# RWKV-7 tiles of a hybrid decoder step: query products by block-diagonal queries, first-level products by 32x32 transposes on VectorE

## The chip, the cores and the metric

The kernel runs on one core of one Trainium2 chip. The metric is the device time of one execution in microseconds. Lower is better.

## The reference, cut to what matters

The program is one inference step of a small hybrid trunk: an even layer (differential attention beside RWKV-7 time mixing, then a dense feed-forward part) and an odd layer (gMLP, then eight experts), for 256 prompt tokens and 8 sequences of 8 sample tokens. The change touches only the RWKV-7 recurrence: 8 heads, each with a 64x64 state.

```python
def step(s, inp):
    r_t, w_t, k_t, v_t, kk_t, a_t = inp
    sa = jnp.einsum('nhvk,nhk->nhv', s, kk_t)
    s = (s * w_t[:, :, None, :] - sa[..., None] * (kk_t * a_t)[:, :, None, :]
         + v_t[..., None] * k_t[:, :, None, :])
    return s, jnp.einsum('nhvk,nhk->nhv', s, r_t)
```

## The kernel before, in words

The recurrence is computed in chunks of 32 tokens (`RC`), four chunks side by side in a tile of 128 columns. There are three tiles (`TILES`): tiles 0 and 1 hold the prompt, tile 2 the sample tokens (16 columns for each sequence, so eight half chunks). Heads lie two to a partition block: pair k (0 to 3), half h (0 or 1), so a "block" is (k, chunk c) and everything small is done for 16 blocks and 2 halves. Each of these small products is a matmul of a 32-row or 64-row corner of the array, in fp32, which the trace shows as two TensorE records (and two weight loads).

For each tile `rtile_tensor`, `rtile_vector` and `rtile_scalar` run in step, each with its own semaphore count (`P_.at`, `D_.at`, `A_.at`). In the order of TensorE:

- First products (`first_products`): 32 matmuls "q" (L1619, queries against `b`, banks 4 and 5), 32 "b" and 32 "k" (L1623, each against `r` and queries side by side). VectorE masks "q" and "b" into `PM[0]` and `PM[1]` (`inverse_start_vector`, L1448 and L1450): a strictly triangular 32x32 matrix and its transpose.
- Levels (`level`, L1645): the inverse of one plus a triangular matrix by repeated squaring. Level 1 makes the square and the square's transpose (64 matmuls), which VectorE copies back (L1467); level 2 makes 64 matmuls, level 4 makes 64 (32 in tile 2), level 8 makes 32 (none in tile 2).
- Between them, transposes by 128x128 matmuls (`turn_tensor`, L1600, four to a call, one record each), the 32 products of L1679, and the wide products (`wide`, L1653), after which VectorE writes `UW` (L1503, L1506).
- Query products: for each half h, pair k and chunk c three matmuls of 32 rows by 64 by 32 columns (L1710, L1713, L1715): 96 in a tile. VectorE then writes `RW` (L1510) and ScalarE `Y0` (L1585).
- `pair_products` (L1739, L1741, L1743): 96 matmuls in a prompt tile, 192 in tile 2, of which 96 before the next step.
- `mod_sums` (L353), a piece of unrelated weight work put there to fill waiting: 32 matmuls against streamed weights. SyncE loads four of these weights (1 MB each) as the slots come free.
- The chain of the states: for each chunk `state_change` (L1750, 8 matmuls), VectorE's add (L1543), `state_outputs` (L1760, 8 matmuls). In prompt tiles the first products of the next tile stand after chunks 1, 2 and 3 ("q", "b", "k").

The order on each engine is written by hand; nothing is scheduled by a planner. The TensorE instructions of this part are straight code.

Of the kernel before, what the change touches and what calls it, by code (L numbers as in the profile page):

```python
# [187 lines left out]
def program(nc, ctx, a, o):  # L188
# [1181 lines left out]
    def tile_steps(part):  # L1370
        pe = both("l1", "l2", "l4") + ["x"]
        pe += both("s6") if part else both("l8", "s6", "s7", "s8")
        pe += ["yr", "wc0", "wc1"] + (["as0", "wc2", "as1", "wc3"] if part else ["as0", "as1"])
        pe += ["as2", "as3"] if part else ["as2", "as3", "y"]
        dve = both("c1") + ["m"] + both("g2") + ["nq"] + both("g4")
        dve += ([] if part else both("g8")) + both("uw") + ["rw"] + [f"s{n}" for n in range(4)] + ["yt"]
        act = ["tokv", "xq", "xv", "tokb"] + (["masked"] if part else both("z", "e"))
        act += ["y0"] + [f"ac{p}" for p in range(len(PAIRS[part]))]
        return pe, dve, act
    r_pe, r_dve, r_act = sem("rtile_pe"), sem("rtile_dve"), sem("rtile_act")  # L1380
    r_first, r_masked = sem("rtile_first_products"), sem("rtile_masked")
# [9 lines left out]
    def inside(bank, n):  # L1391
        return ps[:, bank, 0:4 * n * RC].rearrange("p (k x s) -> p k x s", x=n, s=RC)

    own_q = ps[:, 4:6, 0:P].rearrange("p h (k s) -> p h k s", s=RC)
    with_rq = ps[:, 0:4, P:3 * P].rearrange("p b (k x s) -> p b k x s", x=2, s=RC)

    def heads4(m, h):
# [46 lines left out]

    def inverse_start_vector(dve, t):
        part = TILES[t][0]
        dve.wait_ge(r_first, 3 * t + 1)
        nc.vector.tensor_tensor(PM[:, :, 0, :].rearrange(HEADS, k=4), own_q, mask4("low16"), ALU.mult)  # L1448
        dve.wait_ge(r_first, 3 * t + 2)
        nc.vector.tensor_tensor(PM[:, :, 1, :].rearrange(HEADS, k=4), with_rq[:, 0:2, :, 1, :],  # L1450
                                mask4("up16"), ALU.mult).then_inc(r_masked, 1)

    def rtile_vector(dve, t):
        part = TILES[t][0]
# [9 lines left out]
        dve.drain()  # L1464
        for h in range(2):
            dve.wait_ge(r_pe, P_.at(f"l1{h}"))
            nc.vector.tensor_copy(heads4(PM, h)[:, :, 0:2, :], inside(4 + h, 2)).then_inc(r_dve, 1)  # L1467
        if t:
            mod_vector(dve, MOD_TILE[t - 1] + 2, 6)
        dve.wait_ge(r_first, 3 * t + 3)  # L1470
        nc.vector.tensor_tensor(MT.rearrange(HEADS, k=4), with_rq[:, 2:4, :, 1, :],
                                mask4("up16" if part else "up32"), ALU.mult).then_inc(r_dve, 1)
        for h in range(2):
# [25 lines left out]
        for h in range(2):  # L1499
# [4 lines left out]
            else:  # L1504
# [1 line left out]
                nc.vector.tensor_tensor(out, heads4(Z, h).rearrange("p k t -> p (k t)"), ps[:, h, :],  # L1506
                                        ALU.add).then_inc(r_dve, 1)
        dve.wait_ge(r_pe, P_.at("yr"))
        split = "p j (c t) -> p j c t"
        nc.vector.tensor_tensor(RW.rearrange(split, c=4), stR.rearrange(split, c=4),  # L1510
                                ps[:, 4:8, P:2 * P].rearrange("p c (k t) -> p k c t", t=RC), ALU.add
                                ).then_inc(r_dve, 1)
        if t + 1 < len(TILES):
            dve.drain()
            scaled_r_vector(dve, t + 1)
# [36 lines left out]
    def rtile_scalar(act, t):  # L1552
        part = TILES[t][0]
        D_, A_, P_ = rdve[t], ract[t], rpe[t]
        act.wait_ge(r_turn, 4 * t + 1)
        nc.scalar.activation(tokV, ps[:, 7, :], ACT.Copy).then_inc(r_act, 1)
        act.wait_ge(r_turn, 4 * t + 2)
        nc.scalar.activation(X[:, :, 64:P].rearrange("p (h k) v -> p k h v", h=2),
                             ps[:, 6, :].rearrange("p (k h v) -> p k h v", h=2, v=64), ACT.Copy
                             ).then_inc(r_act, 1)  # L1560
        if t + 1 < len(TILES):
            act.wait_ge(r_prod, t + 1)
            exps_scalar(t + 1)
        act.wait_ge(r_pe, P_.at("x"))
        nc.scalar.activation(X[:, :, 0:64], ps[:, 7, :].rearrange("p (g v) -> p g v", v=64), ACT.Copy
                             ).then_inc(r_act, 1)
        act.wait_ge(r_turn, 4 * t + 3)
        nc.scalar.activation(tokK, ps[:, 2, :], ACT.Copy)
        act.wait_ge(r_turn, 4 * t + 4)
        nc.scalar.activation(tokB, ps[:, 3, :], ACT.Copy).then_inc(r_act, 1)  # L1570
        if part:
            act.drain()
            for dst, tok in ((tokBm, tokB), (tokKm, tokK)):
                for x in range(2):
                    last = nc.scalar.activation(dst[x], tok, ACT.Identity,
                                                scale=cst["evenodd"][:, x:x + 1])
            last.then_inc(r_act, 1)
        else:
# [6 lines left out]
        nc.scalar.activation(Y0.rearrange("p j (c t) -> p j c t", c=4),  # L1585
                             ps[:, 4:8, 0:P].rearrange("p c (k t) -> p k c t", t=RC), ACT.Copy
                             ).then_inc(r_act, 1)
# [15 lines left out]
    BLOCKS = [(k, slice(RC * c, RC * c + RC), c) for k in range(4) for c in range(4)]  # L1603

    def first_products(pe, t, which):
        if which == "q":
# [7 lines left out]
        for k, r, c in BLOCKS:  # L1614
            cols = slice(RC * c, RC * c + RC)
            for h in range(2):
                hh = slice(64 * h, 64 * h + 64)
                if which == "q":
                    last = nc.tensor.matmul(ps[r, 4 + h, RC * k:RC * k + RC], stQ[hh, k, cols],  # L1619
                                            stB[hh, k, cols], start=True, stop=True)  # L1620
                    continue
# [7 lines left out]
    def rtile_tensor(pe, t):  # L1629
# [26 lines left out]

        pe.wait_ge(r_masked, t + 1)
        for h in range(2):
            level(h, 2, ((1, 0, 1, 0), (0, 1, 2, 1)))
        if end is not None:  # L1660
            mod_turn(pe, end + 2, 6)
        for h in range(2):
# [34 lines left out]
        for h in range(0 if part else 2):  # L1697
            pe.wait_ge(r_act, A_.at(f"e{h}"))
            wide(h, 0, G, EZ)
        for h in range(2):  # L1700
            pe.wait_ge(r_dve, D_.at(f"uw{h}"))
            hh = slice(64 * h, 64 * h + 64)
            for k in range(4):
                g = 4 * h + k
                for n in range(3):
                    for c in range(4):
                        r = slice(RC * c, RC * c + RC)
                        y = ps[hh, 4 + c, RC * k:RC * k + RC]
                        if n == 0:
                            mm_(y, tokV[r, k * P + 64 * h:k * P + 64 * h + 64], NT[r, g, :],  # L1710
                                start=True, stop=False)
                        elif n == 1:
                            mm_(y, UW[r, g, 0:64], QT[r, g, :], start=False, stop=True)  # L1713
                        else:
                            last = mm_(ps[hh, 4 + c, P + RC * k:P + RC * k + RC], UW[r, g, 64:P],  # L1715
                                       QT[r, g, :], start=True, stop=True)
        last.then_inc(r_pe, 1)

        def pair_products(p):
# [60 lines left out]
        for cc in range(0 if part else 4):  # L1780
# [5 lines left out]
            last = state_outputs(cc, S_)  # L1786
            if cc == 3:
                last.then_inc(r_pe, 1)
            if cc:
                first_products(pe, t + 1, "qbk"[cc - 1])  # L1790


    po = {n: sem("rwkv_post_" + n) for n in ("rk", "rk_sum", "bonus", "g", "g_read", "mean", "cent",
# [81 lines left out]

    def rwkv_tensor(pe):
        rwkv_prep_tensor(pe)
        for which in "qbk":
            first_products(pe, 0, which)
        for t in range(3):  # L1880
            rtile_tensor(pe, t)
# [1174 lines left out]
```

## Time and profile before

| what | us |
|---|---|
| median of 3 runs | 1533.62 (1532.96 to 1535.38) |
| profiled execution: span from first to last instruction | 1534.7 |
| TensorE busy / weight loads | 1378.1 / 1228.0 |
| VectorE busy | 921.7 |
| ScalarE busy | 633.7 |
| GpSimd busy | 151.3 |
| three RWKV tiles, first product to last state | 320.8 to 483 of the span |

For the profiled execution only its span is given; no other time of it is. The span is 1.1 us above the median of the runs and inside their range. Busy time of TensorE counts overlapping matmuls once.

### The profile page before, as it was taken

To read this page: it belongs to the slowest core of one execution; us is meant where nothing else is said; L and a number is where in the kernel's file an instruction comes from. 1 tells how busy PE (TensorE), PEld (TensorE's weight loads), DVE (VectorE), ACT (ScalarE), POOL (GpSimd) and SP (SyncE) were. 2 spreads that over 40 slices of the span, in tenths; PEclk is the share of its full clock that TensorE was granted. 3 is DMA by queue.
4 is the path that set the end of the run, shared out by engine and by line. 5 is a ranking of instruction groups with operands and counts; after the bars stand their busy time and mean duration, and the time that the engine had idled before them with its cause. 6 is when DMAs were issued, how large, how long until landed. Compare 5 with 4: busy or idle time off the path is not lost.

```text
span 1534.7 us, 31354 instructions
## 1 busy us (share of the span) xinstructions
PE 1378.1 (90%) x13001; PEld 1228.0 (80%) x13001; DVE 921.7 (60%) x1201; ACT 633.7 (41%) x694; POOL 151.3 (10%) x116
## 2 busy tenths in 40 slices
PE   5799799667787889999989989978999999999996
PEld 3688554355676679999979989967999999999996
DVE  0565734452424355453655586675788788788886
ACT  1444223320221133233222153344767767767762
POOL 0000034000000000001642030530000000000000
PEclk9899989866867989999989999997999999999996
DMA  7566699514124435444435342435788887888882
GB/s 266 209 235 232 227 385 394 203 71 187 53 94 156 148 136 193 138 158 162 149 108 189 135 127 83 164 125 184 292 315 298 308 324 294 308 310 303 303 300 106
DMA packets 48996, 321.27 MB, mean 209 GB/s; under 512 B 6064, under 2 KB 6208, under 8 KB 19904
## 3 DMA queue, kind: packets, MB, share of 16 engines
q1 hardware_dynamic: 41760, 292.32, 52.4%
q0 software_dynamic: 7136, 27.47, 4.8%
q8 instruction: 80, 1.31, 0.3%
q14 instruction: 20, 0.16, 0.0%
HBM read 315.38 MB, written 4.39 MB: 208 GB/s over the span
## 4 chain that ended last, share of the span: by engine, by line
PE 72%; issue 11%; DVE 7%; DMA 4%; ACT 4%; POOL 1%; DVEq 1%; SPq 0%; POOLq 0%; ACTq 0%
PE ps L341 35%; PE ps L2514 4%; PE ps L2515 4%; PE ps L2516 4%; PE ps L353 2%; PE ps L2465 2%; PE ps L503 2%; PE ps L1645 1%; PE ps L735 1%; ACT wexp L330 1%; DMA ring<-in_w_mod 1%; PE ps L1653 1%; PE ps L1074 1%; PE ps L1750 1%; DVE hT L2645 1%
## 5 line engine op out<-in xcount | busy, mean ns | idle before, releaser
L2434 DVE TENSOR_TENSOR wexp<-ring,wexp 128x2816 fp32r<-128x2816 f32 x98 | 302.9, 3091 | 66.2 <-ACT wexp L330 66.0
L330 ACT ACTIVATE wexp<-ring 128x2816 fp32r<-128x2816 f32 x98 | 250.2, 2553 | 25.9 <-PE ps L2516 25.2
L341 PE MATMUL ps<-hx_hi,wsplit 128*128 128x320 f32 x1088 | 252.0, 315 | 5.4 <-DVE hx_lo L686 2.6
L341 PEld LDWEIGHTS ps<-hx_hi,wsplit 128*128 128x128 f32 x1088 | 186.2, 190 | 14.3 <-issue 9.6
L2514 PE MATMUL ps<-wexp,xg_hi 128*128 128x352 f32 x512 | 168.5, 329 | 2.7 <-DVE xg_lo L2650 2.7
L341 PE MATMUL ps<-hx_lo,wsplit 128*128 128x320 f32 x544 | 169.5, 312 | 0.0
L330 ACT ACTIVATE wsplit<-ring 128x2048 fp32r<-128x2048 f32 (+1 forms) x60 | 119.7, 1995 | 120.0 <-PE ps L341 69.7
L2515 PE MATMUL ps<-wexp,xg_hi 128*128 128x352 f32 x512 | 165.0, 322 | 0.0
L2516 PE MATMUL ps<-wexp,xg_lo 128*128 128x352 f32 x512 | 164.9, 322 | 0.0
L341 PE MATMUL ps<-wexp,he_hi 128*128 128x256 f32 x704 | 128.6, 285 | 0.0
L320 POOL TENSOR_TENSOR wsplit<-ring,wsplit 128x2048 fp32r<-128x2048 f32 (+1 forms) x16 | 85.0, 5313 | 347.4 <-ACT wsplit L330 347.4
L341 PEld LDWEIGHTS ps<-wexp,he_hi 128*128 128x128 f32 x704 | 109.5, 192 | 0.0
L341 PEld LDWEIGHTS ps<-hx_lo,wsplit 128*128 128x128 f32 x544 | 103.8, 191 | 0.0
L341 PE MATMUL ps<-wexp,he_lo 128*128 128x256 f32 x352 | 99.6, 283 | 0.0
L2514 PEld LDWEIGHTS ps<-wexp,xg_hi 128*128 128x128 f32 x512 | 96.9, 189 | 3.1 <-issue 3.0
L2515 PEld LDWEIGHTS ps<-wexp,xg_hi 128*128 128x128 f32 x512 | 97.1, 190 | 0.0
L2516 PEld LDWEIGHTS ps<-wexp,xg_lo 128*128 128x128 f32 x512 | 96.8, 189 | 0.0
L341 PE MATMUL ps<-hid_hi,wsplit 128*128 128x320 f32 x352 | 77.7, 309 | 2.2 <-issue 2.2
L341 PE MATMUL ps<-wsplit,gx_hi 128*128 128x256 f32 (+1 forms) x384 | 70.3, 286 | 7.1 <-DVE gx_lo L686 5.8
L581 DVE TENSOR_TENSOR arena<-arena 128x320 f32<-128x320 f32 x18 | 62.8, 3489 | 21.3 <-ACT arena L608 21.3
L353 PE MATMUL ps<-ring,cT 128*32 128x256 f32 x768 | 56.9, 447 | 12.7 <-issue 5.1
L341 PEld LDWEIGHTS ps<-wexp,he_lo 128*128 128x128 f32 x352 | 67.4, 192 | 0.0
(408 smaller groups left out, 2516.4 us busy)
## 6 DMA issues: line engine op xcount, KB each, us to landing
ring<-in_exp_w SPq DMA_DIRECT2D x100, 1408.0 KB, 6.8
ring<-in_w_mod SPq DMA_DIRECT2D x48, 1024.0 KB, 7.7
ring<-in_ffn_gu SPq DMA_DIRECT2D x22, 1024.0 KB, 4.9
arena<-in_cache_k SPq DMA_DIRECT2D x64, 256.0 KB, 5.8
arena<-in_cache_v POOLq DMA_DIRECT2D x64, 256.0 KB, 5.7
ring<-in_w_in_o SPq DMA_DIRECT2D x16, 1024.0 KB, 4.9
ring<-in_w_in_e SPq DMA_DIRECT2D x13, 1024.0 KB, 5.4
ring<-in_ffn_down SPq DMA_DIRECT2D x8, 1408.0 KB, 6.0
```

Source lines behind the costliest of these rows:

```text
L320: eng.tensor_tensor(lo, slot_view(g0, k, kt, n), hi.bitcast(F32), ALU.subtract).then_inc(lo_ready, 1)
L330: return nc.scalar.activation(out, in_, ACT.Copy)
L341: mm = nc.tensor.matmul(out, u, v, start=first and p == 0, stop=last and p == 2)
L353: mm = nc.tensor.matmul(ps[32 * c:32 * c + 32, bank, 0:2 * P], cT[:, 2 * k + q, :], w[:, q, 256 * c:256 * c + 256], start=k + q == 0, stop ...
L503: mm = nc.tensor.matmul(ps[:, pbank(G_OUT_E, c) + t, 0:T], w[:, q, t * P:t * P + P], mixT[:, q, :], start=q == 0, stop=q == KT - 1)
L581: nc.vector.tensor_tensor(nm.total, nm.total, nm.sq[:, m - 1, :], ALU.add).then_inc(total_tile, 1)
L735: mm = nc.tensor.matmul(ps[:, nm.bank + b, 0:1], nm.sq[:, m, c:c + P], ones[:, 0:1], start=m == 0, stop=m == KT - 1)
L2434: eng.tensor_tensor(lo, ring[:, expert_slot(j), :], hi.bitcast(F32), ALU.subtract).then_inc(lo_exp, 1)
L2465: mm = nc.tensor.matmul(ps[:, 6 + a, :], Psel[0:rows, n, :], h2[0:rows, n, cols], start=n == 0 and h2 is h2_hi, stop=n == 2 and h2 is h2_lo)
L2514: nc.tensor.matmul(out, xg_hi[:, q, :], hi[:, q, :], start=q == 0, stop=False)
L2515: nc.tensor.matmul(out, xg_hi[:, q, :], lo[:, q, :], start=False, stop=False)
L2516: mm = nc.tensor.matmul(out, xg_lo[:, q, :], hi[:, q, :], start=False, stop=q == KT - 1)
```

## The change

Two edits in the RWKV tiles, the same for all three.

First-level products. The 32 "q" matmuls go. `PM[1]` is masked from the "b" products as before, and `PM[0]` is its 32x32 block transpose, made on VectorE (8x32 columns on 128 partitions) after a drain. Of level 1 only the square is multiplied (32 matmuls instead of 64); its transpose is made on VectorE for each half (4x32 columns) after the copy and a drain. The remaining first products of the next tile stand after chunks 1 and 2.

Query products. A buffer `QB` (16 slots of 128 columns) is cleared once by GpSimd. In each tile ScalarE copies the masked queries into its diagonal 32x32 blocks, with four activations. The 96 matmuls become 24 of 128 rows by 64 by 128 columns, accumulated in banks 4 and 5: 8 with `tokV` ahead of the waits for `UW`, 16 with `UW` behind them. ScalarE's `exps_scalar` of the next tile moves behind the copy of the L1679 products; `RW` and `Y0` are read with plain strides.

```diff
@@ rwkv_loads
+        pool.wait_ge(sa_pe[1].sem, sa_pe[1].at("O", NB // 2 - 1))
+        nc.gpsimd.memset(QB[:, :, :], 0.0).then_inc(r_zero, 1)
@@ inverse_start_vector
-        dve.wait_ge(r_first, 3 * t + 1)
-        nc.vector.tensor_tensor(PM[:, :, 0, :].rearrange(HEADS, k=4), own_q, mask4("low16"), ALU.mult)
-        dve.wait_ge(r_first, 3 * t + 2)
+        dve.wait_ge(r_first, 2 * t + 1)
         nc.vector.tensor_tensor(PM[:, :, 1, :].rearrange(HEADS, k=4), with_rq[:, 0:2, :, 1, :],
-                                mask4("up16"), ALU.mult).then_inc(r_masked, 1)
+                                mask4("up16"), ALU.mult)
+        dve.drain()
+        nc.vector.transpose(PM[:, :, 0, :], PM[:, :, 1, :]).then_inc(r_masked, 1)
@@ rtile_vector
-            nc.vector.tensor_copy(heads4(PM, h)[:, :, 0:2, :], inside(4 + h, 2)).then_inc(r_dve, 1)
+            m = heads4(PM, h)
+            nc.vector.tensor_copy(m[:, :, 0, :], inside(4 + h, 1)[:, :, 0, :])
+            dve.drain()
+            nc.vector.transpose(m[:, :, 1, :], m[:, :, 0, :]).then_inc(r_dve, 1)
...
-        nc.vector.tensor_tensor(RW.rearrange(split, c=4), stR.rearrange(split, c=4),
-                                ps[:, 4:8, P:2 * P].rearrange("p c (k t) -> p k c t", t=RC), ALU.add
-                                ).then_inc(r_dve, 1)
+        nc.vector.tensor_tensor(RW, stR, y_rw[:, :, 1, :], ALU.add).then_inc(r_dve, 1)
@@ rtile_scalar
+        act.wait_ge(r_dve, D_.at("nq"))
+        act.wait_ge(r_zero, 1)
+        for c in range(4):
+            r = slice(RC * c, RC * c + RC)
+            last = nc.scalar.activation(QB[r, :, r], QN[r, :, :], ACT.Copy)
+        last.then_inc(r_act, 1)
+        act.wait_ge(r_pe, P_.at("x"))
+        nc.scalar.activation(X[:, :, 0:64], ps[:, 7, :].rearrange("p (g v) -> p g v", v=64), ACT.Copy
+                             ).then_inc(r_act, 1)
         if t + 1 < len(TILES):
             act.wait_ge(r_prod, t + 1)
             exps_scalar(t + 1)
-        act.wait_ge(r_pe, P_.at("x"))
-        nc.scalar.activation(X[:, :, 0:64], ...
@@ rtile_tensor
-            level(h, 2, ((1, 0, 1, 0), (0, 1, 2, 1)))
+            level(h, 1, ((1, 0, 1, 0),))
...
+        pe.wait_ge(r_act, A_.at("qb"))
+        for k in range(4):
+            for h in range(2):
+                mm_(y_rw[64 * h:64 * h + 64, k, 0, :], tokV[:, k * P + 64 * h:k * P + 64 * h + 64],
+                    QB[:, 8 + 4 * h + k, :], start=k % 2 == 0, stop=False)
         for h in range(2):
             pe.wait_ge(r_dve, D_.at(f"uw{h}"))
             for k in range(4):
                 g = 4 * h + k
-                ... (12 matmuls of 32 rows for each k)
+                mm_(y_rw[64 * h:64 * h + 64, k, 0, :], UW[:, g, 0:64], QB[:, g, :], start=False, stop=False)
+                last = mm_(y_rw[64 * h:64 * h + 64, k, 1, :], UW[:, g, 64:P], QB[:, g, :], start=False,
+                           stop=k % 2 == 1)
@@ end of rtile_tensor
-            if cc:
-                first_products(pe, t + 1, "qbk"[cc - 1])
+            if cc in (1, 2):
+                first_products(pe, t + 1, "bk"[cc - 1])
```

## Rows read from the trace of the kernel before

**Rows 1.** The page: its chain by engine.

```profile
PE 72%; issue 11%; DVE 7%; DMA 4%; ACT 4%; POOL 1%; DVEq 1%; SPq 0%; POOLq 0%; ACTq 0%
```

**Rows 2.** Stretches of tiles 0 and 2: us, busy (instructions), clock, DMA share, GB/s.

```profile
320.80:362.60 41.80, 30.50 (x1296) 27.57 (x1296) 13.78 (x32) 8.44 (x14) 0.00 (x0) 0.70 0.28 104
...
429.30:454.00 24.70, 21.87 (x856) 19.65 (x858) 8.40 (x25) 7.01 (x11) 0.00 (x0) 0.64 0.02 5
```

**Rows 3.** TensorE's timeline, tile 0: start, us, line, records [idle before, what ended it].

```profile
324.25 0.97 PE L1623 MATMUL ps<-arena 64*32 64x64 f32 x49 [1.89 <-issue]
...
327.98 2.46 PE L1645 MATMUL ps<-arena 32*32 32x32 f32 x128 [1.54 <-issue]
...
331.71 1.27 PE L1645 MATMUL ps<-arena 32*32 32x64 f32 x49 [1.27 <-issue]
...
339.05 0.69 PE L1645 MATMUL ps<-arena 32*32 32x32 f32 x58 [1.11 <-issue]
```

**Rows 4.** DMA queues, 320 to 480 us: packets, MB, share.

```profile
q8 instruction: 36, 0.59, 1.5%
```

**Rows 5.** TensorE's timeline: the first records after two longer stops.

```profile
349.93 0.40 PE L1653 MATMUL ps<-arena 32*32 32x128 f32 x2 [3.34 <-issue]
...
376.45 0.87 PE L1623 MATMUL ps<-arena 64*32 64x64 f32 x37 [3.16 <-issue]
```

**Rows 6.** Stretches of 2 us around the first longer stop and a rise.

```profile
336.00:338.00 2.00, 1.94 (x126) 1.83 (x118) 0.92 (x4) 1.10 (x4) 0.00 (x0) 0.71 0.03 8
...
346.00:348.00 2.00, 0.58 (x22) 0.31 (x10) 0.43 (x1) 0.00 (x0) 0.00 (x0) 1.00 1.04 373
```

**Rows 7.** Query products, then pair products: tile 0 apart, tile 1 together, tile 2 apart.

```profile
350.30:356.30 6.00, 4.35 (x189) 4.22 (x188) 0.69 (x1) 0.00 (x0) 0.00 (x0) 0.54 0.38 158
356.30:362.70 6.40, 5.93 (x214) 5.62 (x214) 2.23 (x4) 1.62 (x2) 0.00 (x0) 0.50 0.01 3
...
402.90:413.50 10.60, 7.66 (x392) 7.14 (x392) 3.14 (x6) 1.62 (x2) 0.00 (x0) 0.78 0.02 5
...
443.30:447.40 4.10, 3.49 (x210) 3.38 (x209) 0.71 (x2) 1.27 (x3) 0.00 (x0) 0.87 0.02 4
447.40:454.00 6.60, 5.35 (x190) 5.04 (x187) 2.06 (x3) 1.62 (x2) 0.00 (x0) 0.50 0.02 5
```

**Rows 8.** TensorE's timeline: transposes at the low and the full clock.

```profile
332.91 1.97 PE L1600 MATMUL ps<-consts,arena 128*128 128x128 f32 x8
...
396.39 1.09 PE L1600 MATMUL ps<-consts,arena 128*128 128x128 f32 x8
```

**Rows 9.** TensorE's groups by form: line, shapes, records, busy us, mean ns.

```profile
L1091 PE MATMUL ps<-arena 128*64 128x512 f32 x128 | 30.9, 627 | 0.0
```

**Rows 10.** VectorE's timeline between tiles 0 and 1, and TensorE's restart.

```profile
378.42 0.42 DVE L1543 TENSOR_TENSOR arena<-arena,ps 128x256 f32<-128x256 f32 x1 [4.45 <-PE ps L1750]
378.93 0.42 DVE L1448 TENSOR_TENSOR arena<-ps,consts 128x256 f32<-128x256 f32 x1
...
380.66 1.91 PE L1645 MATMUL ps<-arena 32*32 32x32 f32 x122
```

**Rows 11.** VectorE's timeline: a small copy, and the slowest operation per column.

```profile
304.21 2.15 DVE L1335 RECIPROCAL arena<-arena 128x320 f32<-128x320 f32 x1
...
390.22 0.29 DVE L1489 COPY arena<-ps 128x128 f32<-128x128 f32 x1 [0.48 <-PE ps L1645]
```

**Rows 12.** ScalarE in tile 2, and its copy of 512 columns on 8 partitions.

```profile
438.03 0.60 ACT L1558 ACTIVATE arena<-ps 128x512 f32<-128x512 f32 x1 [0.26 <-PE ps L1600]
...
440.29 0.60 ACT L1565 ACTIVATE arena<-ps 128x512 f32<-128x512 f32 x1 [1.66 <-PE ps L1679]
...
L1126 ACT ACTIVATE arena<-ps 8x512 f32<-8x512 f32 x8 | 4.7, 586 | 22.6 <-PE ps L1080 22.6
```

**Rows 13.** GpSimd: a memset of 2560 columns; the timeline where the new one lands.

```profile
L2456 POOL MEMSET hT<- 128x2560 f32 x1 | 2.2, 2232 | 12.7 <-PE ps L2282 12.7
...
285.24 1.06 PE L1100 MATMUL ps<-consts,arena 128*128 128x8 f32 x8 [0.80 <-DVE arena L1061]
```

More of the change, by code:

```diff
@@ L1205, in program @@
     pends = [aR.take(4, 4), aR.take(4, 4), aR.take(4, NB)]
+    QB = aR.take(16, P)
     tokBm, tokKm = ([v[:, 4 * x:4 * x + 4, :].rearrange("p k t -> p (k t)") for x in range(2)]
@@ L1376, in tile_steps @@
         dve += ([] if part else both("g8")) + both("uw") + ["rw"] + [f"s{n}" for n in range(4)] + ["yt"]
-        act = ["tokv", "xq", "xv", "tokb"] + (["masked"] if part else both("z", "e"))
+        act = ["tokv", "xq", "qb", "xv", "tokb"] + (["masked"] if part else both("z", "e"))
         act += ["y0"] + [f"ac{p}" for p in range(len(PAIRS[part]))]
@@ L1381, in program @@
     r_first, r_masked = sem("rtile_first_products"), sem("rtile_masked")
+    r_zero = sem("rtile_diagonals_cleared")
     r_turn, r_prod, r_exps = sem("rtile_turned"), sem("rtile_products"), sem("rtile_exponentials")
@@ L1392, in inside @@
         return ps[:, bank, 0:4 * n * RC].rearrange("p (k x s) -> p k x s", x=n, s=RC)
-    own_q = ps[:, 4:6, 0:P].rearrange("p h (k s) -> p h k s", s=RC)
+    y_rw = ps[:, 4:6, :].rearrange("p b (k x t) -> p (b k) x t", x=2, t=P)
     with_rq = ps[:, 0:4, P:3 * P].rearrange("p b (k x s) -> p b k x s", x=2, s=RC)
@@ L1466, in rtile_vector @@
             dve.wait_ge(r_pe, P_.at(f"l1{h}"))
-            nc.vector.tensor_copy(heads4(PM, h)[:, :, 0:2, :], inside(4 + h, 2)).then_inc(r_dve, 1)
+            m = heads4(PM, h)
+            nc.vector.tensor_copy(m[:, :, 0, :], inside(4 + h, 1)[:, :, 0, :])
+            dve.drain()
+            nc.vector.transpose(m[:, :, 1, :], m[:, :, 0, :]).then_inc(r_dve, 1)
         if t:
             mod_vector(dve, MOD_TILE[t - 1] + 2, 6)
-        dve.wait_ge(r_first, 3 * t + 3)
+        dve.wait_ge(r_first, 2 * t + 2)
         nc.vector.tensor_tensor(MT.rearrange(HEADS, k=4), with_rq[:, 2:4, :, 1, :],
@@ L1508, in rtile_vector @@
         dve.wait_ge(r_pe, P_.at("yr"))
-        split = "p j (c t) -> p j c t"
-        nc.vector.tensor_tensor(RW.rearrange(split, c=4), stR.rearrange(split, c=4),
-                                ps[:, 4:8, P:2 * P].rearrange("p c (k t) -> p k c t", t=RC), ALU.add
-                                ).then_inc(r_dve, 1)
+        nc.vector.tensor_tensor(RW, stR, y_rw[:, :, 1, :], ALU.add).then_inc(r_dve, 1)
         if t + 1 < len(TILES):
@@ L1563, in rtile_scalar @@
             exps_scalar(t + 1)
-        act.wait_ge(r_pe, P_.at("x"))
-        nc.scalar.activation(X[:, :, 0:64], ps[:, 7, :].rearrange("p (g v) -> p g v", v=64), ACT.Copy
-                             ).then_inc(r_act, 1)
         act.wait_ge(r_turn, 4 * t + 3)
@@ L1584, in rtile_scalar @@
         act.wait_ge(r_dve, D_.at("rw"))
-        nc.scalar.activation(Y0.rearrange("p j (c t) -> p j c t", c=4),
-                             ps[:, 4:8, 0:P].rearrange("p c (k t) -> p k c t", t=RC), ACT.Copy
-                             ).then_inc(r_act, 1)
+        nc.scalar.activation(Y0, y_rw[:, :, 0, :], ACT.Copy).then_inc(r_act, 1)
         for p in range(len(PAIRS[part])):
@@ L1605, in first_products @@
     def first_products(pe, t, which):
-        if which == "q":
+        if which == "b":
             pe.wait_ge(r_prod, t + 1)
@@ L1617, in first_products @@
                 hh = slice(64 * h, 64 * h + 64)
[L1618 to L1621, printed above, removed]
                 lhsT, bank = (stB, h) if which == "b" else (stK, 2 + h)
@@ L1699, in rtile_tensor @@
             wide(h, 0, G, EZ)
+        pe.wait_ge(r_act, A_.at("qb"))
[3 more added lines that the diff above has]
+                    QB[:, 8 + 4 * h + k, :], start=k % 2 == 0, stop=False)
         for h in range(2):
             pe.wait_ge(r_dve, D_.at(f"uw{h}"))
-            hh = slice(64 * h, 64 * h + 64)
             for k in range(4):
                 g = 4 * h + k
[L1705 to L1716, printed above, removed]
+                mm_(y_rw[64 * h:64 * h + 64, k, 0, :], UW[:, g, 0:64], QB[:, g, :], start=False, stop=False)
+                last = mm_(y_rw[64 * h:64 * h + 64, k, 1, :], UW[:, g, 64:P], QB[:, g, :], start=False,
+                           stop=k % 2 == 1)
         last.then_inc(r_pe, 1)
@@ L1877, in rwkv_tensor @@
         rwkv_prep_tensor(pe)
-        for which in "qbk":
+        for which in "bk":
             first_products(pe, 0, which)
```

## The prediction

> **What bounds the kernel now.** Four views, in this order.
>
> The page's chain first: TensorE holds 72% of the path and "issue", time in which it waits for nothing that the profile shows, 11% [rows 1]. The part changed lies on that path from 320.8 to 483 us.
>
> Then the stretches by tile. In tile 0 up to `mod_sums` TensorE is busy 30.50 of 41.80 us, VectorE 13.78, ScalarE 8.44; in tile 2 up to the same point 21.87 of 24.70, 8.40 and 7.01 [rows 2]. No engine is full. TensorE's timeline shows what the rest is: it stops in the middle of a run of like matmuls, for 1.1 to 1.9 us, and starts again at 324.25, 327.98 and 331.71: 3.73 us apart both times, with 128 records from one start to the next [rows 3]. A record comes with one weight load, so that is 256 instructions. The queue that carries instructions moved 36 packets of 0.59/36 MB = 16 KB in the 160 us [rows 4]. I read this as follows: TensorE's code arrives in blocks of 256 instructions, one in about 3.7 us, 29 ns for each record. The busy sums fit: tile 0 runs 1296 records, 10.1 blocks, 37.5 us of its 41.80; tile 2 runs 856, 6.7 blocks, 24.7 us of its 24.70 [rows 2]. The small matmuls themselves are quicker (128 in 2.46 us at 327.98, at the low clock [rows 3]). So the path here is set by how many instructions TensorE has, and a removed record is worth 29 ns, if its place doesn't fill with a wait.
>
> Third, longer stops of 3.34 and 3.16 us come in stretches in which the DMA engines are full with the 1 MB weights (share 1.04 in 346 to 348) [rows 5, 6]. There are four, one after level 8 of tile 0 and one with each `mod_sums`. Their triggers stay, so I leave them as they are.
>
> Fourth, the clock. It is 1.00 or 0.50 (2.4 or 1.2 GHz), 0.71 in a stretch that has both [rows 6]. The query products ran at a mean of 0.54 in tile 0 and 0.87 in tile 2; tile 1 has 0.78 with its pair products [rows 7].
>
> **The change part by part.** Removed in each tile: 32 "q" and 32 level-1 matmuls, 128 records; 96 query matmuls for 24, 192 records for 48. In all 816 records, 6.4 blocks, 23.8 us if every one lay in code-bound time. They do not:
>
> 1. First products and level 1 of tile 0. 128 records are one whole block, and nothing between 320.8 and 331.7 but code holds TensorE up. One block goes: -3.7 us. Bounds: 0 if VectorE's longer way to level 2 fills it, -3.7.
>
> 2. Level 1 of tiles 1 and 2. 64 records each, 64 x 29 ns = 1.85 us: -3.7 together. VectorE now makes copy, drain, transpose instead of one copy of 0.42 us. The trace has no transpose. A copy of 128 columns took 0.29 us, the dearest operation per column, RECIPROCAL, 2.15 us for 320, 0.86 for 128 [rows 11]. Bounds of a transpose of 128 columns 0.2 and 0.9; I take 0.3, by the copy, as data only pass through, with 0.1 for the drain (two dependent adds start 0.51 us apart, 0.42 of it work [rows 10]). `c1` of the first half then comes 0.3 us later after its matmuls than before (0.29 + 0.1 + 0.3 for 0.42), while TensorE still has the second half of level 1. Bounds -4.4 and -1.
>
> 3. The passage from tile to tile. "q" stood after chunk 1, "k" after chunk 3; now nothing stands after chunk 3. From VectorE's last state add (378.42) the new order is: mask 0.51 us later (378.93), 0.42, drain 0.1, transpose of 256 columns 0.4, ready at about 379.9. Before, level 1 started at 380.66, behind "k" [rows 10]. So -0.8 in tile 1; at tile 2 the same count gives -0.3: -1.1 together. Bounds: 0 and -3 (all 128 "q" records by code). With a transpose of 1.7 us (RECIPROCAL's rate) it is +1 for each tile.
>
> 4. Query and pair products. Before: 12.4 us (350.3 to 362.7), 10.6 and 10.7, 33.7 in all [rows 7]. After: the rate of a record of 128 columns is 1.09/8 = 0.136 us at the full clock and 1.97/8 = 0.246 at the low one, with overlap at the ends taken off 0.128 and 0.238 [rows 8]. Eight `tokV` matmuls alternate between the halves, and such column halves run side by side: L1091 took 30.9/128 = 0.241 us a record of 512 columns where one lasts 0.6 [rows 9]. So 16 records count as 8. The 16 `UW` matmuls of one half follow each other in the same columns: 32 records. Together 40 x 0.128 = 5.1 us at full, 40 x 0.238 = 9.5 at low. That is as long as before or longer; but in 5 us only 96 instructions go, the next block comes in meanwhile, and the 192 pair records run at their own rate: 5.93/214 = 28 ns at the low clock, 5.3 us [rows 7]; at full I take the 3.49/210 = 17 ns of tile 2's query products, 3.3 us [rows 7]. Full throughout: 8.4 us a tile. Low throughout: 14.8. I take tile 0 as the hard one (the clock fell just as they began; 7.0 for query products, between the two, and 5.3): 12.3; tiles 1 and 2 at 5.1 + 4.3 (the mean of 3.3 and 5.3): 9.4 each. Sum 31.1: -2.6. Bounds -8.5 and +10.7.
>
> 5. ScalarE. Four activations of 512 columns; eight partitions with 512 took 0.586 us, so few partitions don't help: 2.4 us a tile [rows 12]. They wait for `nq` and stand ahead of the copy that the wide products need. ScalarE was idle there, 1.66 us in tile 2 [rows 12]; in tiles 0 and 1 level 4 has 64 matmuls, twice as many as in tile 2, to pass meanwhile, and I count nothing. In tile 2 the copy started 440.29 - 438.03 = 2.26 us after the one ahead; now 0.60 + 2.4 = 3.0 at least: +0.7. Bounds 0 and +2.5. The exponentials move behind it and still end before the turned `stKd` is there.
>
> 6. GpSimd's memset: 2048 columns, 2.2 x 2048/2560 = 1.8 us [rows 13]. It is free to run from the end of the sample attention, and its first reader is ScalarE in tile 0, behind the whole preparation: 0. `RW` and `Y0` read the same number of columns: 0.
>
> Sum: -3.7 - 3.7 - 1.1 - 2.6 + 0.7 = -10.4 us. 1534.7 - 10.4 = 1524.3 us of span; the median lies 1.1 us below the span (no more of the profiled execution's time is given), so **1523 us**.
>
> **A rule against it.** The reading of code as the bound comes from rows 3 and 4: 128 records, 3.73 us, again and again. The Trainium skill (Runtime: NRT & Kernel Launch, Instruction fetch mechanics) says otherwise: TensorE has room for 2048 instructions, blocks of 256 are fetched ahead, and fetching is hidden behind the rate of issue. The trace agrees on the size of the block and disagrees on the hiding. By that rule the sum would be that of rival C.
>
> **The rivals.**
>
> A. The clock stays up. Behind more large matmuls the stops that precede each fall are fewer. Part 4 gives -8.5 for -2.6, and `mod_sums` gains up to 1: -17.3, about 1516. For it: tile 2's products had 0.87 [rows 7]. Against: stops by the full DMA engines stay [rows 5], and in the pair products of tiles 0 and 2 the clock was 0.50 for 6 us on end [rows 7].
>
> B. VectorE's transposes are slow. At RECIPROCAL's rate each 128 columns cost 0.9 us and 256 cost 1.7: part 3 becomes +2, part 2 falls to -2, part 1 to -2.5: -2.2, about 1531. Against: VectorE is busy in 8.40 of 24.70 us [rows 2]; but these stand in the chain.
>
> C. Code doesn't bind, the stops are something else that stays. Then only execution counts: 64 records at 19 ns (2.46/128 [rows 3]) go, 1.2 us, twice in tile 0 and once in the others, where "q" covers a wait: -4.8; the query products of tile 2 ran at 17 ns a record [rows 7], 3.2 us for 192, against 5.1 now: 3 x 1.9, +5.7; ScalarE +0.7. About +1.6, 1535. Against it: 128 to a stop in tile 0, and 24.7 us for 6.7 blocks.
>
> D. The other side, and the one I take as the slower case: the query products run at 1.2 GHz throughout. 9.5 us instead of 5.1 for 40 record slots, and pair products 5.3: 3 x 14.8 = 44.4 against 33.7, +10.7; with the other parts (-3.7 - 3.7 - 1.1 + 0.7) +2.9: 1536.5. It decides from the point where the mean of a tile's two parts passes 33.7/3 + 7.8/3 = 13.8 us. For it: the clock of tile 0 was 0.54 and the stop ahead of these products, by a full DMA, stays [rows 5, 7]. Against: tile 1 and 2 had 0.78 and 0.87.
>
> **How the numbers follow.** Forecast 0.50, A 0.20, B 0.12, C 0.06, D 0.07, and 0.05 that the gain goes into longer stops elsewhere, no change. A measurement of this kernel tells some 0.2%, 3 us, from no change: faster means under 1530.5, slower over 1536.7. Faster: 0.50 + 0.20 + part of B 0.07, and a little of the rest 0.03: 0.80. C and D end at that edge: slower 0.07, same 0.13. Range: from A, 1515, to B, 1531.
>
> **What would show it.** Level 1 has 32 matmuls and one stop less ahead of level 2: the restart at 339.05 in level 8 of tile 0 [rows 3] comes at about 335.3. Stops are again 128 records apart. Query products of tiles 1 and 2 take 5.1 us, without a stop inside; pair products behind them 3.3 to 5.3. The state chain to level 1 of the next tile shortens by under 1 us. Transposes take 0.3 and 0.4. The forecast is wrong if the stops no longer keep to the count of records, if the clock in the query products is 0.50 in all tiles, if a transpose takes over 0.8 us, or if TensorE waits for `qb`.

## The result, and the profile after

The changed kernel takes 1514.26 us (median of 4 runs, 1506.17 to 1515.62), the one before 1533.94 in the same comparison: ratio 0.9855, interval 0.9828 to 0.9882, 20 us less. Forecast was 1523, range 1515 to 1531: the direction was right, the size half of what came, and the range missed the time by 0.7 us. Two more comparisons of the same changed kernel gave 0.9841 (0.9817 to 0.9865) and 0.9854 (0.9831 to 0.9878).

The page after, its head: busy us and instructions, then the slices; the chain's first line.

```profile
span 1511.3 us, 29753 instructions
PE 1364.9 (90%) x12185; PEld 1216.4 (80%) x12185; DVE 922.6 (61%) x1207; ACT 641.0 (42%) x706; POOL 153.6 (10%) x117
PEclk9899998778887899999989999987999999999997
PE 72%; issue 10%; DVE 7%; DMA 4%; ACT 4%; POOL 1%; DVEq 1%; SPq 0%; POOLq 0%; ACTq 0%
```

The count of records agrees with the edit: 816 TensorE records fewer (13001 to 12185). This profile was of an execution of 1513.26 us, 2.0 above its span.

TensorE's timeline of the changed kernel, where it starts again after a stop or a wait (start, us, line, records, idle before and what ended it); it answers to [rows 3, 5].

```profile
327.08 0.62 PE L1649 MATMUL ps<-arena 32*32 32x32 f32 x49 [1.23 <-issue]
330.53 1.27 PE L1649 MATMUL ps<-arena 32*32 32x64 f32 x49 [1.25 <-issue]
338.14 0.69 PE L1649 MATMUL ps<-arena 32*32 32x32 f32 x58 [0.98 <-issue]
347.37 0.40 PE L1657 MATMUL ps<-arena 32*32 32x128 f32 x2 [1.97 <-issue]
...
367.59 0.64 PE L1627 MATMUL ps<-arena 64*32 64x64 f32 x21 [3.02 <-issue]
...
407.41 0.51 PE L1749 MATMUL ps<-arena 64*64 64x64 f32 x11 [1.50 <-issue]
...
444.49 0.18 PE L1759 MATMUL ps<-arena 64*64 64x16 f32 x1 [2.68 <-issue]
```

The tiles begin at 323.64 us here and not at 320.83, so compare distances: the restart with 58 records of level 8 comes 14.50 us after the first product; before it was 339.05 - 320.83 = 18.22 [rows 3]. One restart of four is gone: 3.72 us. The second row, 3.45 us behind the first, is again 128 records on. The rows of 1.97, 3.02, 1.50 and 2.68 us are the longer stops.

Query and pair products of the three tiles, then `mod_sums` behind each (stretch, length, TensorE, weight loads, VectorE, ScalarE, GpSimd, clock, DMA share, GB/s). First after, then before for the weight work, whose rows were not shown; the first three answer to [rows 7].

```profile
347.80:354.80 7.00, 7.00 (x244) 6.76 (x247) 2.20 (x4) 1.62 (x2) 0.00 (x0) 1.00 0.47 195
354.80:359.80 5.00, 4.26 (x69) 2.46 (x68) 0.72 (x2) 1.02 (x1) 0.00 (x0) 1.00 0.24 66
391.90:398.90 7.00, 7.00 (x245) 6.76 (x248) 2.47 (x5) 1.62 (x2) 0.00 (x0) 1.00 0.01 2
398.90:402.50 3.60, 3.60 (x69) 1.99 (x68) 0.67 (x2) 1.02 (x1) 0.00 (x0) 1.00 0.32 86
425.30:433.50 8.20, 7.14 (x243) 6.83 (x240) 2.64 (x4) 4.24 (x6) 0.00 (x0) 1.00 0.01 2
433.50:437.20 3.70, 3.65 (x66) 2.45 (x67) 0.12 (x1) 0.03 (x1) 0.00 (x0) 1.00 0.34 93
```

```profile
362.70:368.80 6.10, 6.10 (x66) 2.74 (x66) 0.00 (x0) 1.02 (x1) 0.00 (x0) 0.58 0.53 175
413.50:418.20 4.70, 4.70 (x67) 2.30 (x69) 0.00 (x0) 1.02 (x1) 0.00 (x0) 0.77 0.36 96
454.00:458.90 4.90, 4.90 (x67) 2.34 (x68) 0.00 (x0) 1.02 (x1) 0.00 (x0) 0.73 0.36 102
```

That is where the unforeseen time lies: the clock is 1.00 in all six stretches, TensorE is busy without a gap in the products of tiles 0 and 1, and what took 33.7 us takes 22.2. In tile 2 it waits 1.11 us for ScalarE ahead of `mod_sums`.

The whole stage in one table. Each number is the distance between the first records of two steps in TensorE's timeline of a profiled execution; "level" includes all up to the wide products; "chain" is the state chain up to level 1 of the next tile; "rest" is the second half of tile 2. The last three columns are single parts of the change and a regrouping, told below.

| step, us | before | after | after, 2nd and 3rd profile | levels alone | queries alone | split |
|---|---|---|---|---|---|---|
| first and level, tile 0 | 19.87 | 16.15 | 16.23, 16.13 | 15.85 | 19.20 | 16.49 |
| level, tile 1 | 16.75 | 14.03 | 15.04, 14.20 | 13.74 | 15.80 | 12.92 |
| level, tile 2 | 11.92 | 11.34 | 12.51, 12.70 | 8.18 | 13.28 | 9.18 |
| wide, three tiles | 17.11 | 16.75 | 16.87, 15.81 | 18.77 | 16.92 | 16.61 |
| query and pair, three tiles | 33.58 | 22.35 | 22.20, 22.81 | 33.56 | 23.79 | 39.91 |
| `mod_sums`, three tiles | 15.70 | 12.12 | 13.33, 11.64 | 16.61 | 11.80 | 12.46 |
| chain, tiles 0 and 1 | 23.05 | 20.76 | 21.40, 19.86 | 20.77 | 24.41 | 24.69 |
| rest | 22.02 | 20.61 | 20.46, 20.63 | 19.01 | 20.76 | 22.03 |
| sum | 160.0 | 134.1 | 138.0, 133.8 | 146.5 | 146.0 | 154.3 |

The stage gains 22 to 26 us in the three profiles; whole executions vary by several us too, from 1508.65 to 1514.42 in one comparison.

### The profile page after: what moved, and what is told of

The parts are those of the page before. It is cut to its first block, busy times and chain, and to the rows that moved or that the text cites. A ratio compares the mean times of both kernels' runs of the same rounds, so it can differ in the third digit from the quotient of the medians.

```text
span 1511.3 us, 29753 instructions
## 1 busy us (share of the span) xinstructions
PE 1364.9 (90%) x12185; PEld 1216.4 (80%) x12185; DVE 922.6 (61%) x1207; ACT 641.0 (42%) x706; POOL 153.6 (10%) x117
## 4 chain that ended last, share of the span: by engine, by line
PE 72%; issue 10%; DVE 7%; DMA 4%; ACT 4%; POOL 1%; DVEq 1%; SPq 0%; POOLq 0%; ACTq 0%
PE ps L341 35%; PE ps L2513 4%; PE ps L2514 4%; PE ps L2515 4%; PE ps L353 2%; PE ps L2464 2%; PE ps L503 2%; ACT wexp L330 1%; PE ps L735 1%; PE ps L1657 1%; PE ps L1649 1%; PE ps L1091 1%; DMA ring<-in_w_mod 1%; PE ps L1749 1%; DVE hT L2644 1%
## 5 line engine op out<-in xcount | busy, mean ns | idle before, releaser
L341 PEld LDWEIGHTS ps<-hx_hi,wsplit 128*128 128x128 f32 x1088 | 184.8, 189 | 13.8 <-issue 9.2
L353 PE MATMUL ps<-ring,cT 128*32 128x256 f32 x768 | 51.9, 412 | 14.1 <-issue 5.9
```

Of the source, the lines that this page charges most:

```text
L341: mm = nc.tensor.matmul(out, u, v, start=first and p == 0, stop=last and p == 2)
L353: mm = nc.tensor.matmul(ps[32 * c:32 * c + 32, bank, 0:2 * P], cT[:, 2 * k + q, :], w[:, q, 256 * c:256 * c + 256], start=k + q == 0, stop ...
```

## The experiments

Two readings of the unforeseen part are tried. The code theory: TensorE has fewer instructions to wait for, at 29 ns a record, wherever they lie. The clock theory: the large query products keep the granted clock at 1.00, and so the pair products and `mod_sums` behind them run faster. Where a run is set against "the changed kernel", that is its run of 1511.18 us, against 1535.55 before; the later comparisons had 1535.43 and 1535.26 before.

**The changed kernel again** (and a third time beside the last experiment).

> The changed kernel once more, for a second profile and a narrower interval. Theory 1 (the change as a whole is worth 20 us; the profile's 2.7 us later start of the tiles, 323.6 against 320.8 us, is chance of the sample attention's transfers): 1514 us again, but the start of the tiles varies between profiles. Rival (GpSimd's memset or its place costs 2.7 us in the preparation): the tiles start again at 323.6 us or later.

1511.18 us. The tiles begin at 322.81. In the nine other profiles with the memset, told below or above, it is 323.64, 325.29, 322.50, 316.82, 319.57, 324.35, 319.20, 319.87 and 322.70; without it 318.57 (levels alone) and 320.83 (before). With the memset it scatters by 8 us, the two without lie inside that scatter, and the memset took 1.80 us each time. So the later start isn't shown to be the change's doing; two profiles without the memset are too few to rule out a us or two.

> The changed kernel on the same chip as the run beside it: 1511 to 1514 us; a third profile of it, with the clock at 1.00 in the query and pair products of all three tiles.

1511.72 us, a span of 1510.6. The clock was 1.00 from 344 to 356 and from 386 to 404 us.

**Levels alone**: the 96 small query products, their reads and ScalarE's order put back, no `QB`.

```diff
-        pe.wait_ge(r_act, A_.at("qb"))
...
+                        if n == 0:
+                            mm_(y, tokV[r, k * P + 64 * h:k * P + 64 * h + 64], NT[r, g, :],
+                                start=True, stop=False)
```

> Transposes and fewer first products alone; the query products stay 96 small matmuls. My prediction's parts 1 to 3: -8.5 us, about 1525. The clock theory adds nothing here, since query and pair products keep their small matmuls: their three stretches stay at 33 to 34 us, and the clock is low again in the pair products. Rival (the whole gain of the change comes from instructions fewer, 29 ns a record, wherever they lie): 384 records, -11 us, about 1523.

1521.51 us, 14.0 below the kernel before (ratio 0.9918, 0.9895 to 0.9940). More than either number expected. Query and pair products took 33.56 us, what they took before, as the clock theory said; behind the fall in tile 0 the clock stayed down:

```profile
346.00:359.00 13.00, 10.38 (x296) 8.55 (x296) 2.23 (x4) 2.65 (x3) 0.00 (x0) 0.50 0.05 17
```

The gain lies in the levels (48.5 to 37.8 us), the chains and the rest. The level stage of tile 2 took 8.18 us without a stop in it; in the changed kernel 11.3 to 12.7, of which 0.5 to 0.95 is a wait for ScalarE behind its diagonal copies, which levels alone doesn't have. The remainder fits block boundaries that fall elsewhere, but no run tests that.

**Queries alone**: first products and level 1 as before, `own_q` back in banks 4 and 5.

```diff
+            if cc:
+                first_products(pe, t + 1, "qbk"[cc - 1])
-            if cc in (1, 2):
-                first_products(pe, t + 1, "bk"[cc - 1])
```

> Block-diagonal queries alone; first products and level 1 as before. Clock theory: query and pair products fall from 33.7 us to about 22 and the weight work behind them from 15.7 to 12.5, so -14 us, about 1520. Prediction's part 4 with part 5: -1.9 us, 1532. Code alone (432 records at 29 ns): -12.5 us, with the clock in the pair products still at 0.50.

1522.09 us, 13.5 below (ratio 0.9913, 0.9891 to 0.9936). Query and pair products fell to 23.79 us and `mod_sums` to 11.80: both terms of the clock theory's -14. In tile 0 the query products still took 5.77 us, at a mean clock of 0.70, and the pair products behind them 2.86 at 1.00. The two halves sum to -27.5, the whole is -20 to -24; that they share stops is likely and not shown.

The totals don't choose between the two theories. Records alone, at 29 ns, give -11.1 us for the levels (-14.0 measured), -12.5 for the queries (-13.5) and -23.8 for both (-20 to -24). What speaks for the clock is the rows of the clock itself, and the reordering below.

**The same query products split in four**, 96 matmuls of 128 rows by 64 by 32 columns.

```diff
+                for c, r in enumerate(parts4):
+                    mm_(y_rw[64 * h:64 * h + 64, k, 0, r], UW[:, g, 0:64], QB[:, g, r], start=False,
+                        stop=False)
-                mm_(y_rw[64 * h:64 * h + 64, k, 0, :], UW[:, g, 0:64], QB[:, g, :], start=False, stop=False)
```

> The changed kernel with each of the 24 query products split into four of 32 columns: 96 matmuls, as many instructions as before, but of 128 rows by 64. It tells the clock from the count of instructions. Clock theory (the clock stays up since the large matmuls keep the array busy, the count matters little): under 3 us above the changed kernel, clock 1.00 in the pair products. Count theory (144 records fewer in a tile are what pays, 432 x 29 ns): +10 to +12.5 us, about 1526, with stops 128 records apart in query and pair products again.

1526.79 us, 15.6 above the changed kernel. Neither theory: in the query products there was no stop, TensorE was busy all the time at the full clock. One stop came behind them, 1.76 us in the pair products of tile 0.

```profile
341.00:351.00 10.00, 10.00 (x214) 9.76 (x217) 0.90 (x2) 0.00 (x0) 0.00 (x0) 1.00 0.37 153
351.00:356.00 5.00, 3.22 (x196) 2.91 (x188) 2.02 (x4) 1.91 (x3) 0.00 (x0) 1.00 0.01 3
392.00:402.00 10.00, 10.00 (x249) 9.96 (x251) 1.15 (x2) 0.08 (x1) 0.00 (x0) 1.00 0.01 3
```

192 such records take 9.46 us, 49 ns each, in every tile: the `tokV` records 34, the `UW` records 58. With 128 columns the `UW` records take 109 ns, so a quarter of the columns costs over half the time. So the count of instructions could not be tried this way. It does show that pair products keep their 2.9 us (tile 1) behind 192 records, if those take 9.5 us.

**128 records without work in each tile**: 64 matmuls of 32x32 by 8 columns behind level 1, into a bank nothing reads.

```diff
+        for n in range(2):
+            for k, r, c in BLOCKS:
+                for h in range(2):
+                    mm_(ps[r, 6, 8 * k:8 * k + 8], ident[r, RC * c:RC * c + RC],
+                        ident[r, RC * c:RC * c + 8], start=True, stop=True)
```

> The changed kernel with 64 more matmuls of 32 rows by 32 by 8 columns behind level 1 of each tile, into a free bank that nothing reads: 128 records, 256 instructions a tile, with next to no work in them. Theory (code arrives in blocks of 256 instructions, 3.7 us apart, and the level stage waits for it): +3.7 us a tile, +11 us in all, and one stop more in each level stage. Rival (the stops are something else; the records cost only their own 14 ns at most): +1.8 us a tile less what the wait for VectorE's transposes hides, +4 to +5 us in all.

1524.41 us, 13.2 above the changed kernel in the comparison ahead. The level stages, in each tile up to the wide products: 14.26 to 17.70, 14.03 to 17.48, 11.34 to 14.96: +3.44, +3.45, +3.62 against the first profile of the changed kernel. Against the other two, tile 0 gives 3.5 and 3.7, but tiles 1 and 2 only 2.3 to 3.3. The stops of tile 0 (the extra records are L1667):

```profile
323.27 0.61 PE L1649 MATMUL ps<-arena 32*32 32x32 f32 x48 [1.49 <-issue]
...
326.72 0.86 PE L1667 MATMUL ps<-consts 32*32 32x8 f32 x48 [2.10 <-issue]
...
330.17 1.27 PE L1649 MATMUL ps<-arena 32*32 32x64 f32 x49 [0.95 <-issue]
```

3.45 us apart, twice; 78 of the extra records ran in 0.90 us and then waited 2.10. Records that cost 12 ns of work cost 27. This is the price of an instruction with next to no work in it, and rival C falls. Tile 0 shows it cleanly; in tile 1 the clock was 0.50 and the 128 records took 2.34 us by themselves. That what is waited for is code rests on the instruction queue's packets [rows 4] and on the last experiment.

**Diagonals written by GpSimd.**

```diff
+    def diagonals_pool(pool):
+        for t in range(3):
+            pool.wait_ge(r_dve, rdve[t].at("nq"))
+            for c in range(4):
+                r = slice(RC * c, RC * c + RC)
+                last = nc.gpsimd.tensor_copy(QB[r, :, r], QN[r, :, :])
+            last.then_inc(r_diag, 1)
```

> The changed kernel with the diagonal blocks of the queries written by GpSimd instead of ScalarE. ScalarE's 2.4 us a tile go from its own queue. Theory (ScalarE's copies hold TensorE up in tile 2 alone, 0.52 us ahead of the wide products): -0.5 us, within the scatter. Rival (the later exponentials and copies cost more than that in tiles 0 and 1 too): -2 us or more. If GpSimd's copies take over 1.5 us each, the query products wait for them: slower.

1513.41 us (ratio 0.9856, 0.9824 to 0.9888): the same. GpSimd's copy took 0.607 us, ScalarE's 0.623. A gain of 2 us is not seen; -0.5 can't be told. The profiled execution was the longest, 1522.72 us. In it the clock fell in tile 0's query products, though TensorE's own instructions are those of the changed kernel:

```profile
350.00:352.00 2.00, 1.87 (x20) 1.67 (x21) 0.69 (x1) 0.00 (x0) 0.00 (x0) 0.75 1.03 434
352.00:354.00 2.00, 2.00 (x11) 2.00 (x10) 0.00 (x0) 0.00 (x0) 0.00 (x0) 0.50 0.80 332
354.00:356.00 2.00, 2.00 (x22) 2.00 (x21) 0.00 (x0) 0.00 (x0) 0.00 (x0) 0.90 0.05 20
```

They took 5.78 us for 4.13; the pair products behind them took 2.86 at 1.00.

**Pair products ahead of the query products.**

```diff
+        for h in range(2):
+            pe.wait_ge(r_dve, D_.at(f"uw{h}"))
         pair_products(0)
         pair_products(1)
+        pe.wait_ge(r_act, A_.at("qb"))
+        ... (the 24 query products)
```

> The changed kernel with the pair products 0 and 1 ahead of the query products instead of behind them; same instructions. It tells why the pair products took 2.9 us instead of 5.9 to 6.4. Code theory (the 48 records of the large query products take 4.1 us, and the next block of code arrives meanwhile): ahead of them the 192 pair records need their 29 ns each again, 5.5 us a tile, with a stop inside, though the clock is 1.00; +2.6 us a tile less what the query products then cover, some +4 to +8 us in all. Clock theory (2.4 GHz alone makes them fast): still about 3 us where the clock is 1.00, the sum unchanged but for Y0, which comes later, +1 to +3 us.

1526.96 us, 16 above. Pair and query products with what they wait for, of tiles 0 and 1:

```profile
345.30:351.10 5.80, 5.10 (x192) 4.80 (x192) 0.00 (x0) 0.00 (x0) 0.00 (x0) 0.54 0.39 161
351.10:359.10 8.00, 6.55 (x49) 6.33 (x49) 1.32 (x2) 0.70 (x2) 0.00 (x0) 0.69 0.00 0
397.80:402.10 4.30, 3.05 (x192) 2.92 (x192) 0.00 (x0) 0.00 (x0) 0.00 (x0) 1.00 0.02 4
402.10:407.80 5.70, 4.25 (x57) 3.98 (x49) 1.17 (x2) 0.69 (x2) 0.00 (x0) 1.00 0.01 3
```

At the full clock the pair products took 4.30 us, 3.05 of it work, for 2.88 behind the large ones: 1.3 us of stops came back. In tile 0, at the low clock for all but its start, 5.80. So of the 3 us by which the changed kernel's pair products are faster, about half is the clock and half the code that arrives meanwhile; neither theory alone. This split comes from two tiles of one profile and is an estimate. The rest of the 16 us is for the most part waiting: 0.9 for `UW` (in tile 2 1.6 for ScalarE's masked copies, L1585), 1.45 for `RW` and then `Y0`, 2.4 more for the query products in tile 0, which began at the low clock.

**A stop of 2 to 7 us ahead of the query products**: ScalarE's diagonal copies late and twice.

```diff
-        act.wait_ge(r_dve, D_.at("nq"))
...
+        for x in range(2):
+            for c in range(4):
+                r = slice(RC * c, RC * c + RC)
+                last = nc.scalar.activation(QB[r, :, r], QN[r, :, :], ACT.Copy)
+            act.drain()
```

> The changed kernel with ScalarE's diagonal copies made twice and only behind its other copies, right ahead of the query products: TensorE stands idle there for 4 to 5 us a tile. It shows the price of the low clock in these stages. Clock theory: the clock falls to 0.50 in query and pair products, which go from 4.1 and 2.9 us to about 8 and 5.3 where it is low throughout: the idle time of 12 to 15 us and up to 19 us more. If the clock rises again at once within the large products: the idle time and under 6 us more.

1527.49 us, 16 above. TensorE waited 1.32, 3.96 and 6.36 us for ScalarE. The wide stretches, which end with that wait, grew by 12.7 us together; the query products took 5.77, 5.50 and 6.85 us for 4.13: 5.7 more, under the 6 of the second case; the pair products 2.86 and 2.91. The clock around tiles 0 and 1:

```profile
344.00:346.00 2.00, 0.68 (x13) 0.64 (x14) 0.69 (x1) 1.29 (x3) 0.00 (x0) 1.00 1.03 434
346.00:348.00 2.00, 2.00 (x19) 2.00 (x14) 0.00 (x0) 0.00 (x0) 0.00 (x0) 0.60 0.44 180
348.00:350.00 2.00, 2.00 (x16) 2.00 (x15) 0.00 (x0) 0.00 (x0) 0.00 (x0) 0.55 0.02 8
350.00:352.00 2.00, 2.00 (x69) 1.83 (x69) 0.69 (x1) 0.04 (x1) 0.00 (x0) 1.00 0.00 0
...
394.00:396.00 2.00, 1.26 (x12) 1.26 (x14) 0.00 (x0) 0.68 (x2) 0.00 (x0) 0.54 0.00 0
396.00:398.00 2.00, 2.00 (x17) 2.00 (x14) 0.00 (x0) 0.00 (x0) 0.00 (x0) 0.60 0.00 0
398.00:400.00 2.00, 2.00 (x24) 2.00 (x23) 0.00 (x0) 0.00 (x0) 0.00 (x0) 1.00 0.04 8
```

The rows show that the clock does fall behind the stop, and is up again within the large products, before the pair products begin. In tile 2 it was 0.50 and 0.51 from 436 to 442 us and 1.00 from 442, with the pair products from 443.14. With the small ones in tile 0 of the kernel before it was 0.54 and 0.50 through both stages [rows 7].

**The weights loaded one at a time.**

```diff
+            sp.wait_ge(chunk_done, c + g1 + 1)
+            if i and k:
+                sp.wait_ge(landed[slot(g1, k - 1)], 16 * (use(g1, k - 1, i) + 1))
```

> The changed kernel with the 1 MB weight loads behind the first four of the RWKV stage issued one at a time, each when the one before it has landed. It tests the cause of the longer stops. Theory (a block of code waits behind the queued weights in the DMA engines): the stops of 3.0, 1.5 and 2.7 us in the state chains of the three tiles shrink to 1 us or less each; -3 to -5 us. Rival (any load under way delays the code as much): the sum of these stops stays within 1 us, since the loads now last longer.

1510.26 us, 1.5 below the changed kernel beside it, with intervals that overlap (0.9815 to 0.9861, 0.9831 to 0.9878): no proven gain. The stops themselves did what the theory says:

```profile
366.81 0.42 PE L1627 MATMUL ps<-arena 64*32 64x64 f32 x21 [0.56 <-issue]
405.15 0.51 PE L1749 MATMUL ps<-arena 64*64 64x64 f32 x11 [0.81 <-issue]
409.80 0.72 PE L1649 MATMUL ps<-arena 32*32 32x32 f32 x60 [0.44 <-issue]
415.17 1.49 PE L1649 MATMUL ps<-arena 32*32 32x32 f32 x62 [2.55 <-issue]
...
444.96 0.18 PE L1759 MATMUL ps<-arena 64*64 64x16 f32 x1 [0.36 <-issue]
```

The three stops fell from 3.02, 1.50 and 2.68 us to 0.56, 0.81 and 0.36. The chain of tile 0 took 8.02 us for 11.14. But the level stages behind took 15.42 and 15.05 us for 14.03 and 11.34, with a stop of 2.37 in tile 1 and one of 2.55 in tile 2: what is gained in the chain is partly waited for there. The stop ahead of tile 0's query products, behind the first four loads, which are still issued together, was 3.62 us, and these products took 5.78 us at a mean clock of 0.70. It is the version with the lowest median, by less than these runs can tell.

## Why the prediction was right in its direction and wrong in its size

**The bound** was right. Blocks of 128 records, 3.5 to 3.7 us apart, hold the level stages up: one restart less in tile 0, and 128 empty records cost 2.3 to 3.7 us a tile. The Trainium skill's rule that fetching is hidden (Runtime: NRT & Kernel Launch, Instruction fetch mechanics) does not hold in this stage: 78 records of 12 ns were followed by a stop of 2.10 us. Its size of a block, 256 instructions, fits the 128 records with their 128 weight loads from restart to restart.

**Parts 1 and 2.** Part 1: -3.7 predicted, -3.7 measured. Part 2 with ScalarE's +0.7: -3.0 predicted for the two level stages; -3.3, -1.1 and -1.8 in the three profiles. The transposes took 0.45 us for 256 columns and 0.31 for 128, against 0.4 and 0.3; rival B falls. VectorE and ScalarE in front of level 2 and of the wide products:

```profile
325.03 0.45 DVE L1455 STREAM_TRANSPOSE arena<-arena 128x256 f32<-128x256 f32 x1
...
327.85 0.31 DVE L1474 STREAM_TRANSPOSE arena<-arena 128x128 f32<-128x128 f32 x1
...
420.15 2.53 ACT L1569 ACTIVATE arena<-arena 32x512 f32<-32x512 f32 x4
...
423.40 1.95 PE L1657 MATMUL ps<-arena 32*32 32x128 f32 x64 [0.52 <-ACT arena L1572]
```

The four copies took 2.53 us, and TensorE waited 0.52, 0.85 and 0.95 us for ScalarE in tile 2 in the three profiles, against 0.7.

**Part 3.** -1.1 predicted, -1.7 to -3.2 measured in the two chains, and -1.4 to -1.6 in the rest of tile 2, which I had not counted. That fewer records ahead of it bring its code earlier is my guess; no run isolates it.

**Part 4** is the step that failed: -2.6 predicted, -10.8 to -11.4 measured. Two terms were mis-sized and one was read wrong. Query products: 0.128 us a slot from a transpose's record, 5.1 us a tile; measured, 48 records in 4.13 us, 0.103 for each of my 40 slots, 1.0 us less a tile. The pair products: 5.3 and twice 4.3, measured 2.9, 2.9 and 4.1 (1.1 of it a wait for ScalarE). And the clock: I put tile 0 down as low, 7.0 us for its query products and 5.3 for its pair products, because it had fallen there and the stop ahead of it stays. The stop stayed (1.97, 2.25 and 2.52 us), but the clock was at 1.00 in both products in all three profiles, and they took 4.13 and 2.9. The fall itself was no error: it came in five other runs with large products in tile 0 (queries alone, diagonals by GpSimd, weights one at a time, the made stop, and pair products first). In the first four of these the query products took 5.8 us, and the clock was up before the pair products, which took 2.9. Against the forecast's 31.1 us the three tiles took 22.35: the record's size makes 2.9 us of the 8.7, tile 0's clock in its query products 1.9, and the pair products, 13.9 forecast and 9.9 measured, the other 4.0. So the step that failed is this: I priced the pair products at 5.3 and 4.3 us by letting the low clock of [rows 7] last on into them, which it did behind small query products and in no run behind large ones that came first. Whether the rows of the products do it, or the code stops that they no longer have, is open: split in four, with 128 rows and no stops, the clock held as well.

The stop's length alone doesn't say when the clock falls: it stayed at 1.00 behind 2.52 us in the third profile and fell behind 2.52 us in the run with GpSimd's copies. Rival A had the clock at 1.00 throughout and -8.5 for the part, at a chance of 0.20. It was the nearest case, but its reason, fewer stops ahead of these products, was not what came.

**`mod_sums`.** Nothing predicted (up to -1 in rival A), -2.4 to -4.1 measured: in tiles 1 and 2 its records ran at 56 ns at the full clock, and at 73 to 96 in the three tiles before. The trace of the kernel before had the row, 6.10 us at a clock of 0.58, and I did not cost it.

**Part 5 and 6**: near, and small. **Rival D** fell: with a low clock held through both products it needed 13.8 us a tile; the worst case made on purpose had 11.1 (6.85 + 4.25).

**The conversion** of the span to the time: I took 1.1 off, while the profiled execution of the changed kernel lay 2.0 above its span. The forecast doesn't suffer: the median before less 10.4 is 1523.2 too. The gain is what was wrong, -10.4 for -19.7.

**The sums.** Rival B's terms, with part 4 kept, are +2, -2, -2.5, -2.6 and +0.7: -4.4 and about 1529, not -2.2 and 1531, so the upper end of the range was 2 us too high. The plain count of records, 23.8 us, was worked out and set aside, and lies nearer to the result than the forecast. None of the four signs of a wrong forecast came: none of them would have told a clock that stays up.

## What to carry to other kernels

Where TensorE stops in the middle of like matmuls at even counts of records, price each instruction by the distance of the restarts over the records between them, and test it by adding empty records. Then look which steps around run at the low clock and what they consist of: replacing many small products by a few large ones paid here in fewer blocks of code, in time for the next block to arrive, and in the clock of what follows. How the gain divides between code and clock is an estimate from one reordering, about half each for the pair products. And a large product pays only while its columns are long: with the query products split in four, query and pair products took 39.91 us, more than the 33.58 before.

## What the runs showed of the hardware that I had not expected

- Large products (128 rows by 64 by 128 columns) that began at the low clock ended at the full one: 0.60 and 0.55 in 346 to 350 us and 1.00 from 350 with the made stop. Behind the 32-row products the clock was still 0.50 through the pair products, though TensorE was busy in 5.93 of 6.40 us [rows 7]; with levels alone it was 0.50 for 13 us.
- A `UW` record of 128 rows by 64 by 32 columns takes 58 ns at the full clock, one of 128 columns 109 ns, while 32-row records of 32 columns took 17 ns each [rows 7].
- With 1 MB weight loads queued four deep, TensorE's stops in the three state chains lasted 1.0 to 3.3 us in three profiles; with one load in flight 0.4 to 0.8 us, though stops of 2.4 and 2.6 us then came in the level stages.
- ScalarE's copy of 512 columns takes 0.62 us on 32 partitions, GpSimd's 0.61, about as long as ScalarE's on 128 (0.60).
